# Where block one's coefficient spreads, a Gelu table load and block two's comparisons stand in the expert layer of a two-block network

## The chip, the cores and the metric

The kernel runs on one core of one Trainium2 chip. The metric is the time of one execution of the program on the device, in microseconds (us). All data are fp32.

## The reference, cut to what matters

A network of two blocks is applied to 256 tokens of width 2048. The change concerns only its last part, the retrieval of single-neuron experts. For each token 128 experts (8 heads of 16) are picked out of 16,384. Of each pick a row of `expert_u` is multiplied with the token, the result goes through Gelu and is weighted, and the weighted rows of `expert_v` are added up:

```python
def chunk(args):
    xc, ic, wc = args                                  # 128 tokens, their picks, softmax weights
    a = jnp.einsum('td,ted->te', xc, expert_u[ic])
    a = jax.nn.gelu(a, approximate=False) * wc
    return jnp.einsum('te,ted->td', a, expert_v[ic])
```

Two chunks of 128 tokens make up the 256. The text calls them block one (tk = 0) and block two (tk = 1).

## The kernel before

The last stage handles 256 picks ("rows"), numbers 0 to 127 for block one and 128 to 255 for block two. One row means one expert for each of 128 tokens, one token to a partition.

**Gathers of u.** GpSimd (POOL) issues one indirect transfer of 128 x 2048 fp32 (1 MB) for each row, in order of row number (line 526). Each goes into one of 8 slots once the row that held the slot has been read. Where that row was VectorE's, POOL waits for its product; where it was TensorE's, POOL waits for its transposes (`row_turned`). Row 255 takes the slot of row 244, row 250 that of row 239, row 245 that of row 234, row 240 that of row 229. Since POOL works in order, every later gather is queued behind such a wait, those of v too.

**Products.** VectorE (DVE) multiplies most rows with the tokens and sums (`dot`, line 2345). Every fifth row from 144 to 244 (`TURN_LATE`, 21 rows) goes to TensorE (PE) in its place: `turn_and_dot` transposes it into PSUM (line 1057), ScalarE (ACT) copies it out in two halves (`keep_row`, line 1487), and PE multiplies it (line 1067). DVE reads the diagonal of that product (`read_diagonal`, line 2355) eight rows later in its own order: that of row 244 stands after the product of row 252 and ahead of those of rows 253, 254 and 255.

**Spreads of block one.** For half of the output width (`v_blocks`) the coefficients are spread to a matrix `mix` of tokens by all experts, in 32 groups for each block. A group of block one is made on ACT: eight Abs (line 1463), one Relu (1468), four scaled Copy (1471); then PE forms four outer products (`spread_coefs`, line 1045), and ACT copies them into `mix` (`keep_mix`, line 1477). These groups follow the 21 TensorE rows in the program order of both engines: after its own row, each has those groups that `spreads_after(n)` gives, ACT making the next group ahead of the copy of the one before. With 21 rows the counts are 1, 2, 1, 2, ... and 2 on the last two rows, 239 and 244.

**Hand-over.** After the last row ACT does `keep_mix` of group 31, `keep_picks(1)` (line 1445, which signals `turned_kept` 3), `dots_gelu(1)` (line 1450), and, when DVE has multiplied by the softmax weights (`coefficients(1)`, line 2361) and PE has transposed the result, `keep_coefs(1)` (line 1454, `turned_kept` 4). The Exp of block two (`gate_exp(1)`, line 1441) stands between rows 219 and 224 (`EXP_AT` is 222).

**The burst of block two.** Then 32 groups for block two: DVE marks the comparisons of a group (`one_hots`, line 2383, two buffers, so group g waits for the spread of group g - 2), ACT weighs them (`weigh_hot`, line 1527), PE spreads them (line 1045), ACT copies. Between two comparisons DVE adds one gathered v row (`v_add`, line 2370 for the first, 2373 for others). The v rows come through POOL in order (line 538, 0.5 MB each, five slots in the burst); rows 4, 9, ..., 39 are added by PE (`add_row`, line 1095) after groups 2 and 3, 6 and 7 and so on. The program of SP waits for all 64 spreads before it loads the third block of `v_blocks` (line 460), and the dense products (line 1104) follow. After the burst everything is the reading of v rows and v blocks until the end.

Of the kernel before, what the change touches and what calls it, by code (L numbers as in the profile page):

```python
# [24 lines left out]
P = 128  # L25
# [196 lines left out]
def build(nc, xT, ctxT, consts, conds, vecs, weights, first, ada, keysT, wsT, bs, peer_u, v_rows, v_blocks, out):  # L222
    x_kept = nc.dram_tensor("x_kept", (P, 2 * D), F32).ap()
    with ExitStack() as ctx:
# [121 lines left out]
        def spreads_after(n):  # L346

            late = pe_rows_before(2 * NSLOT) - pe_rows_before(NSLOT + SEL)
            i = pe_rows_before(n) - pe_rows_before(NSLOT + SEL)
            return range(P // 4 * i // late, P // 4 * (i + 1) // late)  # L350

        def u_slot(n):
            s = ROW_SLOT[n]
# [788 lines left out]
        def _(act):  # L1142
# [295 lines left out]
            def gate_exp(tk):  # L1438
                act.wait_ge(gexp_in, tk + 1)
                g = gate_w[:, tk * P:(tk + 1) * P]  # L1440
                nc.scalar.activation(g, g, ACT.Exp).then_inc(gexp_out, 1)
# [33 lines left out]
            def keep_mix(tk, g):  # L1475
                act.wait_ge(spread, tk * (P // 4) + g + 1)
                nc.scalar.activation(mix[tk][:, :, 4 * g:4 * g + 4, :],  # L1477
                                     G[g % 2][:, :].rearrange("p (t a j) -> p a t j", t=4, a=P // FREED), ACT.Copy).then_inc(mix_in, 1)
# [28 lines left out]
            for n in range(NSLOT + SEL, 2 * NSLOT):  # L1507
                if on_pe(n):
                    keep_row(n)
                    for g in spreads_after(n):  # L1510
                        one_hots(g)
                        if g > 0:
                            keep_mix(0, g - 1)
                if n == EXP_AT:
                    gate_exp(1)
            keep_mix(0, P // 4 - 1)
            keep_picks(1)
            dots_gelu(1)
# [29 lines left out]
        def _(dve):  # L1548
# [809 lines left out]
            def coefficients(tk):  # L2358

                dve.wait_ge(gelu_done, tk + 1)  # L2360
                step(tt(dots[:, 1, tk, :], dots[:, 0, tk, :], gate_w[:, tk * P:(tk + 1) * P], ALU.mult), on=coef_ready)
# [14 lines left out]
            def one_hots(g):  # L2376

                if g >= 2:
                    dve.wait_ge(spread, P // 4 + g - 1)
                both = hot[1][:, g % 2, :, :].rearrange("p s (k n) -> p s k n", k=4)  # L2380
                where = kept[:, 256:512].rearrange("p (s n) -> p s n", s=2)[:, :, 4 * g:4 * g + 4]
                keys_of_all = C("iota_keys").unsqueeze(1).unsqueeze(1).to_broadcast([P, 2, 4, P])
                V_.tensor_tensor(both, keys_of_all, where.unsqueeze(3).to_broadcast([P, 2, 4, P]),
                                 ALU.is_equal).then_inc(hot_marked, 1)
# [5 lines left out]
            for n in range(2 * NSLOT):  # L2390
                if not on_pe(n):
                    dot(n)
                for m in PE_ROWS:
                    if READ_BEHIND[m] == n:
                        read_diagonal(m)
                if parts < 8 * HEADS and (n % 2 == 1 if n < SEL else n % 4 == 0):
                    pick_part(parts)
                    parts += 1
                    if parts % (4 * HEADS) == 0:
                        shares[n + 12] = parts // (4 * HEADS) - 1  # L2400
                if n in shares:
                    share_picks(shares[n])
                if n == NSLOT + SEL - 1:
                    coefficients(0)
            coefficients(1)
            dve.wait_ge(turned_kept, 4)
            dve.wait_ge(mix_in, P // 4)
            in_burst = [n for n in range(P // 4 + len(V_ON_PE)) if n not in V_ON_PE]
            for g in range(P // 4):
                one_hots(g)  # L2410
                v_add(in_burst[g])

            def finish_gathered(tk):

# [141 lines left out]
```

## Time and profile before

| what | value |
|---|---|
| median of 3 runs | 3021.34 us |
| lowest and highest run | 3015.57 and 3021.46 us |
| span of the profiled execution | 3016.0 us |
| PE busy in it | 2695.6 us (89%) |
| DVE busy in it | 2225.4 us (74%) |
| ACT busy in it | 604.3 us (20%) |
| bytes moved in it | 943.17 MB, mean 313 GB/s |

The span is that from the first to the last instruction of one execution; it lies 0.4 us above the fastest run and 5.3 us below the median. Busy shares are means over stages of very different kinds, and the part that the change touches is only the stretch from about 2200 us to 2564 us.

### The profile page before, as it was taken

What the parts mean: (1) busy time and instruction counts of PE and PEld (TensorE: products, weight loads), DVE (VectorE), ACT (ScalarE), POOL (GpSimd) and SP (SyncE); (2) the same over time, 40 slices, a digit from 0 to 9 for tenths busy, and PEclk for the clock granted to TensorE, in tenths of its full rate; (3) what the DMA queues carried; (4) which work ended last, traced back from release to release, by engine and by line L of the source; (5) the groups of instructions that cost most, each with busy time, mean ns of one, the idle gap of its engine ahead of it and who ended that gap; (6) DMA issues with size and microseconds to landing.
All of it is one profiled execution on the core that took longest, in us unless ns stands there. A gap on an engine that the chain in (4) does not pass through costs nothing.

```text
span 3016.0 us, 30033 instructions
## 1 busy us (share of the span) xinstructions
PE 2695.6 (89%) x11380; PEld 2092.8 (69%) x11380; DVE 2225.4 (74%) x3027; ACT 604.3 (20%) x1263; POOL 927.4 (31%) x732
## 2 busy tenths in 40 slices
PE   5899899999999999999999999676676667999997
PEld 4788678856487688667856688666666655666665
DVE  8979665787896727722667858999999979556666
ACT  1012131020010021012100021122267777000000
POOL 0100000100000101000000003777776777566664
PEclk9999999999999999999999999888787779999999
DMA  8993357968777833322776859999999998999998
GB/s 358 364 374 140 122 214 306 414 267 352 308 318 297 315 112 113 135 102 96 319 279 253 330 207 421 416 421 421 417 417 421 415 399 259 402 415 414 414 414 349
DMA packets 148164, 943.17 MB, mean 313 GB/s; under 512 B 16448, under 2 KB 16448, under 8 KB 50752
## 3 DMA queue, kind: packets, MB, share of 16 engines
q0 software_dynamic: 102528, 612.41, 50.7%
q1 hardware_dynamic: 44352, 320.66, 27.3%
q10 hardware_dynamic: 1152, 8.32, 0.7%
q8 instruction: 85, 1.39, 0.2%
q14 instruction: 47, 0.39, 0.0%
HBM read 937.14 MB, written 4.19 MB: 312 GB/s over the span
## 4 chain that ended last, share of the span: by engine, by line
PE 51%; DMA 19%; DVE 13%; ACT 7%; POOL 5%; issue 4%; DVEq 0%; SPq 0%; ACTq 0%
PE G L554 28%; PE M L801 6%; DMA acc<-v_rows,proj 6%; DMA mix<-v_rows,proj 4%; DMA aring<-ada 4%; PE B L801 3%; DVE proj L1871 3%; DMA vec<-peer_u,proj 3%; ACT vec L1463 2%; DVE aring L1594 2%; POOL acc L538 2%; PE M L1057 2%; DVE vec L2373 2%; PE G L801 2%; POOL aring L526 1%
## 5 line engine op out<-in xcount | busy, mean ns | idle before, releaser
L554 PE MATMUL G<-h,ring 128*128 128x256 f32 x3328 | 737.8, 383 | 11.3 <-ACT h L1195 11.3
L554 PEld LDWEIGHTS G<-h,ring 128*128 128x128 f32 x3328 | 636.8, 192 | 103.6 <-issue 16.3
L511 POOL DMA_DIRECT2D aring<-ada x200 | 105.8, 529 | 1442.6 <-DVE mods L1594 1421.7
L1594 DVE CUSTOM_DVE_ANT_0 aring<-aring,acc,vec 128x2048 f32<-128x2048 f32 x168 | 390.9, 2350 | 53.5 <-DMA aring<-ada 50.3
L554 PE MATMUL G<-proj,ring 128*128 128x256 f32 x1568 | 345.8, 383 | 0.9 <-DVE proj L2191 0.9
L554 PEld LDWEIGHTS G<-proj,ring 128*128 128x128 f32 x1568 | 300.4, 192 | 44.6 <-issue 3.3
L1104 PE MATMUL M<-sq,mix 128*128 128x512 f32 x688 | 301.4, 594 | 0.0
L526 POOL DMA_INDIRECT aring<-peer_u,proj x130 | 236.9, 1822 | 190.7 <-DVE dots L2345 87.6
L1104 PEld LDWEIGHTS M<-sq,mix 128*128 128x128 f32 x688 | 203.7, 297 | 89.2 <-ACT mix L1477 0.7
L2345 DVE CUSTOM_DVE_ANT_0 aring<-sq,aring 128x2048 f32<-128x2048 f32 x104 | 236.7, 2291 | 36.3 <-DMA aring<-peer_u,proj 23.7
L2373 DVE SCALAR_TENSOR_TENSOR vec<-acc,dots,vec 128x1024 f32<-128x1024 f32 x149 | 191.4, 1284 | 94.0 <-DMA acc<-v_rows,proj 83.5
L538 POOL DMA_INDIRECT acc<-v_rows,proj x151 | 206.3, 1366 | 111.7 <-DVE vec L2373 76.5
L526 POOL DMA_INDIRECT ring<-peer_u,proj x109 | 194.4, 1784 | 63.5 <-issue 34.0
L2345 DVE CUSTOM_DVE_ANT_0 ring<-sq,ring 128x2048 f32<-128x2048 f32 x84 | 191.0, 2290 | 5.1 <-DMA ring<-peer_u,proj 4.2
L1146 ACT ACTIVATE proj<-G 128x256 f32<-128x256 f32 (+1 forms) x120 | 46.2, 385 | 630.7 <-PE G L554 630.7
L1487 ACT ACTIVATE acc<-M 128x1024 f32<-128x1024 f32 x102 | 102.7, 1023 | 282.0 <-PE M L1057 281.4
L1104 PE MATMUL M<-proj,mix 128*128 128x512 f32 x336 | 148.0, 593 | 0.7 <-DMA proj<-v_blocks 0.7
L1067 PE MATMUL B<-h,acc 128*128 128x128 f32 x960 | 123.7, 291 | 11.4 <-ACT acc L1487 11.0
L1104 PEld LDWEIGHTS M<-proj,mix 128*128 128x128 f32 x336 | 99.7, 297 | 45.5 <-DMA proj<-v_blocks 1.4
L1067 PEld LDWEIGHTS B<-h,acc 128*128 128x128 f32 x960 | 121.5, 209 | 13.8 <-issue 13.1
L1045 PE MATMUL G<-vec 128*128 128x128 f32 x256 | 51.3, 362 | 86.5 <-ACT vec L1471 86.5
L1057 PE MATMUL M<-cst,ring 128*128 128x128 f32 x400 | 76.4, 371 | 56.2 <-DMA ring<-peer_u,proj 56.2
(462 smaller groups left out, 3691.9 us busy)
## 6 DMA issues: line engine op xcount, KB each, us to landing
ring<-weights SPq DMA_DIRECT2D x217, 1024.0 KB, 5.2
aring<-ada POOLq DMA_DIRECT2D x200, 1024.0 KB, 7.3
sq<-v_blocks SPq DMA_DIRECT2D x43, 1024.0 KB
proj<-v_blocks SPq DMA_DIRECT2D x21, 1024.0 KB
ring<-first SPq DMA_DIRECT2D x16, 1024.0 KB, 6.6
acc<-v_rows,proj POOLq DMA_INDIRECT x151
aring<-peer_u,proj POOLq DMA_INDIRECT x130
acc<-conds ACTq DMA_DIRECT2D x2, 1024.0 KB, 6.8
```

Of the source, the lines that this page charges most:

```text
L511: pool.dma_start(aring[:, n % SLOTS, :], ada[a]).then_inc(ada_in[n % SLOTS], 16)
L526: pool.indirect_dma_start(u_slot(n), None, peer_u, where).then_inc(u_in[ROW_SLOT[n]], 16)
L538: pool.indirect_dma_start(v_slots[V_SLOT[n]], None, v_rows, where).then_inc(v_in[V_SLOT[n]], 16)
L554: mm = nc.tensor.matmul(bank[:, 0:TOK], lhsT=ring[:, slot, weights_at + t * P:weights_at + (t + 1) * P], rhs=rhs[:, t, :], start=(t == ord ...
L801: mm = nc.tensor.matmul(banks[n], lhsT=tokens, rhs=columns, start=(k == 0), stop=(k == 7))
L1057: mm = nc.tensor.transpose(M[:, j * P:(j + 1) * P], u_slot(n)[:, j * P:(j + 1) * P], ident)
L1067: mm = nc.tensor.matmul(O[k % 2][:, 0:P], lhsT=turned_row[:, j * P:(j + 1) * P], rhs=tokens, start=(j == 0), stop=(j == DT - 1))
L1104: mm = nc.tensor.matmul(M[:, tk * HALF + half * 512:tk * HALF + (half + 1) * 512], lhsT=mix[tk][:, j // FREED, :, j % FREED], rhs=blocks[j ...
L1487: nc.scalar.activation(turned_row[:, half * 1024:(half + 1) * 1024], M[:, half * 1024:(half + 1) * 1024], ACT.Copy).then_inc(row_kept, 1)
L1594: V_.tensor_tensor_reduce(out=tile, in0=tile, in1=vector, scale=1.0, scalar=bias, op0=ALU.mult, op1=ALU.add, accum_out=column).then_inc(ad ...
L2345: V_.tensor_tensor_reduce(out=u_slot(n), in0=sq[:, tk * D:(tk + 1) * D], in1=u_slot(n), scale=1.0, scalar=0.0, op0=ALU.mult, op1=ALU.add, ...
L2373: V_.scalar_tensor_tensor(out=y, in0=v_slots[V_SLOT[n]], scalar=c, in1=y, op0=ALU.mult, op1=ALU.add).then_inc(v_added, 1)
```

## The change

Three edits. `spreads_after` deals the 32 groups of block one over the first 20 of the 21 late TensorE rows; the last row, 244, has none after it. ACT runs a one-element Gelu right behind the Exp of block two. On DVE the first two comparisons of block two are made after the last product and ahead of `coefficients(1)`, as soon as the picks are kept (`turned_kept` 3), and inside the burst the comparison of group g + 2 stands directly behind the addition of group g (before, behind that of group g + 1).

```diff
             late = pe_rows_before(2 * NSLOT) - pe_rows_before(NSLOT + SEL)
             i = pe_rows_before(n) - pe_rows_before(NSLOT + SEL)
-            return range(P // 4 * i // late, P // 4 * (i + 1) // late)
+            upto = lambda rows: min(P // 4 * rows // (late - 1), P // 4)
+            return range(upto(i), upto(i + 1))
...
                 if n == EXP_AT:
                     gate_exp(1)
+                    nc.scalar.activation(small[:, 1:2], small[:, 0:1], ACT.Gelu)
...
+            dve.wait_ge(turned_kept, 3)
+            one_hots(0)
+            one_hots(1)
             coefficients(1)
-            dve.wait_ge(turned_kept, 4)
             dve.wait_ge(mix_in, P // 4)
             in_burst = [n for n in range(P // 4 + len(V_ON_PE)) if n not in V_ON_PE]
             for g in range(P // 4):
-                one_hots(g)
                 v_add(in_burst[g])
+                if g + 2 < P // 4:
+                    one_hots(g + 2)
```

The counts of groups after the 21 rows become 1, 2, 1, 2, 2 four times over and 0 after row 244.

## Rows read from the trace of the kernel before

**Rows 1.** Stretches: time, then busy us (instructions) by engine, granted clock, DMA share, GB/s.
```profile
core 0: us, PE busy (x) PEld busy (x) DVE busy (x) ACT busy (x) POOL busy (x), PEclk, DMA share, GB/s
...
2300.00:2400.00 100.00, 71.37 (x472) 68.64 (x471) 96.29 (x173) 72.64 (x168) 69.03 (x39) 0.79 1.01 420
2400.00:2466.00 66.00, 45.54 (x275) 43.73 (x276) 53.84 (x58) 48.85 (x114) 51.26 (x27) 0.72 1.01 415
...
2479.00:2563.00 84.00, 60.27 (x308) 40.57 (x307) 75.88 (x66) 61.07 (x172) 58.52 (x40) 0.94 0.81 265
2563.00:2700.00 137.00, 136.34 (x318) 93.67 (x317) 78.85 (x62) 0.60 (x1) 79.91 (x64) 1.00 1.01 407
2700.00:3016.00 316.00, 297.76 (x694) 205.65 (x693) 208.54 (x165) 0.00 (x0) 193.51 (x148) 0.98 0.98 398
```

**Rows 2.** Timeline of PE: start, length, engine, line, operation [idle before <-releaser]. Rows 149 and 244.
```profile
2209.26 3.20 PE L1057 MATMUL M<-cst,ring 128*128 128x128 f32 x16 [0.79 <-DMA ring<-peer_u,proj]
...
2462.31 3.62 PE L1057 MATMUL M<-cst,aring 128*128 128x128 f32 x16
2465.72 3.78 PE L1067 MATMUL B<-sq,acc 128*128 128x128 f32 x32
```

**Rows 3.** Timeline of ACT: first copies of rows 229, 234, 239, 244; two groups' starts.
```profile
2420.78 1.02 ACT L1487 ACTIVATE acc<-M 128x1024 f32<-128x1024 f32 x1 [2.91 <-PE M L1057]
...
2422.97 2.43 ACT L1463 ACTIVATE vec<-cst 128x128 f32<-128x128 f32 x8
...
2428.28 2.43 ACT L1463 ACTIVATE vec<-cst 128x128 f32<-128x128 f32 x8
...
2437.09 1.02 ACT L1487 ACTIVATE acc<-M 128x1024 f32<-128x1024 f32 x1 [3.40 <-PE M L1057]
...
2447.84 1.02 ACT L1487 ACTIVATE acc<-M 128x1024 f32<-128x1024 f32 x1 [2.78 <-PE M L1057]
...
2464.26 1.02 ACT L1487 ACTIVATE acc<-M 128x1024 f32<-128x1024 f32 x1 [3.39 <-PE M L1057]
```

**Rows 4.** Timeline of DVE: product of row 245, diagonal of row 244, product of row 255.
```profile
2451.46 2.29 DVE L2345 CUSTOM_DVE_ANT_0 aring<-sq,aring 128x2048 f32<-128x2048 f32 x1 [2.65 <-DMA aring<-peer_u,proj]
...
2471.08 0.28 DVE L2355 CUSTOM_DVE_ANT_0 att<-B,cst 128x128 f32<-128x128 f32 x1
...
2476.30 2.29 DVE L2345 CUSTOM_DVE_ANT_0 aring<-sq,aring 128x2048 f32<-128x2048 f32 x1 [0.19 <-DMA aring<-peer_u,proj]
```

**Rows 5.** Timeline of POOL: the gather of row 255.
```profile
2466.20 0.94 POOL L526 DMA_INDIRECT aring<-peer_u,proj  x1 [4.17 <-PE M L1057]
```

**Rows 6.** Timeline of ACT: the Exp's table load and the first copy of row 224.
```profile
2406.66 1.28 ACT L1441 ACT_TABLE_LOAD   x1
...
2410.04 1.02 ACT L1487 ACTIVATE acc<-M 128x1024 f32<-128x1024 f32 x1 [1.77 <-PE M L1057]
```

**Rows 7.** Groups of ACT by line, 2165 to 2490 us: Gelu's table loads (busy, mean ns).
```profile
L1450 ACT ACT_TABLE_LOAD x2 | 2.6, 1283 | 13.3 <-DVE dots L2355 13.3
```

**Rows 8.** Timeline of all engines, from the last product to the third comparison.
```profile
2482.77 0.29 DVE L2361 TENSOR_TENSOR dots<-dots,proj 128x128 f32<-128x128 f32 x1 [4.17 <-ACT dots L1450]
...
2483.62 0.28 ACT L1454 ACTIVATE cst<-G 128x128 f32<-128x128 f32 x1 [0.89 <-PE G L1035]
...
2485.31 1.28 ACT L1527 ACTIVATE proj<-proj,cst 128x128 f32<-128x128 f32 x4 [1.41 <-DVE proj L2383]
...
2488.77 1.22 DVE L2383 TENSOR_TENSOR proj<-cst 128x1024 f32<-128x1024 f32 x1 [0.56 <-PE G L1045]
```

**Rows 9.** Timeline inside the burst: a spread, and two comparisons that follow each other.
```profile
2500.44 1.22 DVE L2383 TENSOR_TENSOR proj<-cst 128x1024 f32<-128x1024 f32 x1
...
2500.69 1.16 PE L1045 MATMUL G<-proj 128*128 128x128 f32 x8 [1.17 <-ACT proj L1527]
...
2502.77 1.22 DVE L2383 TENSOR_TENSOR proj<-cst 128x1024 f32<-128x1024 f32 x1
```

**Rows 10.** Waits in the burst, 2484 to 2563 us: total us, times, longest.
```profile
PE B L1095 <- DMA proj<-v_rows,proj: 3.2, 4, 1.3
```

## The prediction

> **What bounds the kernel now.** I read the table of stretches first, then the timelines of PE, ACT, DVE and POOL around 2200 to 2564 us, last the waits of the burst. [rows 1] say that up to 2466 us the transfers run at 415 to 420 GB/s with a share of 1.01, that the burst from 2479 to 2563 us falls to 265 GB/s, and that afterwards 398 to 407 GB/s are back until the end. The bytes behind the burst are given, so the end moves by as much as the end of the burst moves; the 84 us burst is where time can be won or lost.
>
> Full transfers before the burst do not mean that transfers alone set its start. The reader is to see two lags. PE waited 0.79 us for row 149 to land, so there it had caught up with the data; row 244 it began at 2462.31 [rows 2], though VectorE had taken up row 245, requested after it, at 2451.46 [rows 4]. The data lay there for at least 10.9 us. PE and ACT form a closed circle: PE transposes, ACT copies and makes groups, PE spreads, and only then transposes the next row. From row 229 on, first copies start at 2420.78, 2437.09, 2447.84 and 2464.26 [rows 3]: 16.3 and 16.4 us for a row with two groups, 10.75 for one with one. Second, the slots: the gather of row 255 stood 4.17 us until row 244 was transposed [rows 5]. So at the last row the circle and the transfers are about level. The diagonal of row 244 was ready at 2465.72 + 3.78 = 2469.50 [rows 2] and was read at 2471.08 [rows 4]: 1.6 us to spare.
>
> **The groups on twenty rows.** No work is added or removed, but all 32 groups now stand ahead of row 244, and only 30 did. Rows 219 to 239 take 1, 2, 1, 2, 2 in place of 2, 1, 2, 1, 2, and summed from row 144 two more lie before row 244. One group more costs the circle 5.31 us by ACT's work alone (2428.28 - 2422.97, [rows 3]) or, by the intervals, 16.42 - 10.75 = 5.67. I take 5.6, hence 11.2 us (10.6 to 11.3). What hid these two groups before was the last products of VectorE; that cover is gone. Row 244's product is ready at 2469.50 + 11.2 = 2480.7 rather than 2469.50. VectorE is in order: behind its read of that diagonal (0.28) are the products of rows 253, 254 and 255 (2.29 each, [rows 4]). Last product: 2480.7 + 0.28 + 6.87 = 2487.9, before it was 2476.30 + 2.29 = 2478.59. That is **+9.3 us** (8.4 to 9.4). Row 255 does not come later than that: its gather waits for row 244's transposes, done at about 2465.7 + 11.2 = 2476.9, and the 10.1 us from issue to product in the old trace (2466.20 to 2476.30, [rows 4, 5]), in a fuller queue, would end at 2487.0 against a turn at 2485.6; this is the larger by 1.4 at worst, which I keep for the range. The gathers of rows 235 to 250 wait likewise on rows 224 to 239, in POOL's order; so do v rows 2 and later, behind the last row's product, but the first v row is needed only after 2490. SP's two early blocks wait with it and have over 10 us before their use.
>
> **The Gelu table.** Block two's Gelu has one of the two loads of line 1450, 1.28 us each [rows 7]. No others stand in that stretch, though 30 groups of Abs, Relu and Copy run between; so the moved load lasts. At the Exp it adds 1.28 us and at most as much again for one element. ACT stands idle for 1.77 us there, waiting for PE [rows 6], so I take 0; behind it in ACT's queue is the copy of row 224, and without that cover the circle would lose 1.3. At its old place the load's end matters only beside the comparisons below. The Trainium skill (ScalarE: Activation LUTs, What ACT_TABLE_LOAD costs) puts a switch at 2.66 us, 1.28 for the load and 1.38 for a drain. The trace shows the 1.28 and no drain beside it; by the page a load at the old place would end 0.2 us behind the two comparisons below (2.44), by the row ahead of them.
>
> **The first two comparisons.** From the last product to the first weighing on ACT it was 2485.31 - 2478.59 = 6.7 us [rows 8]. Now: two comparisons 2 x 1.22 [rows 9], during which ACT does the Gelu of one small tile, then the multiplication 0.29, then to the end of the copied coefficients 2483.90 - 2483.06 = 0.84, and 0.1: 3.7 us. That is **-3.0 us** (-1.3 if only the table load goes, -4 at most). The third comparison waits for the first spread, 2488.77 - 2485.31 = 3.5 us behind the weighing before and after. So it is at +6.3.
>
> **The order in the burst.** VectorE's work for a pair stays, 2502.77 - 2500.44 = 2.33 us, and it is the pace [rows 9]. But v rows now come free one pair later measured against the comparisons, since only the addition of group g stands ahead of comparison g + 2. POOL is in order, so the rows that PE adds after every fourth group are requested 2.33 us later, and PE already waits for them, 3.2 us in four waits [rows 10]. Behind that wait in PE's queue is the next spread, which the comparison two groups on needs. The comparison has 2502.77 - 2501.85 = 0.9 us of slack [rows 9]. A held comparison holds the additions behind it and gives the next request the same lead back, so I halve: (2.33 - 0.9) / 2 = 0.7, seven times: **+4.9 us**. The trace cannot show this order; the bounds are 0 (an early comparison hides it, and the few waits of VectorE itself are too small for a gain) and 7 x 2.33 = 16.3. I stay near the low end, for the existing waits are short.
>
> **The sum.** +9.3 - 3.0 + 4.9 = +11.2 us. The profiled span of 3016.0 becomes 3027.2; on the median, 5.3 above it, 3021.34 + 11.2 = **3032.5**.
>
> **The rivals.** (a) The landing of rows, not the circle, sets the last product, and the added groups fill time in which PE would wait for data. Then the last product stays at 2478.6, the 3.0 us are gained, and with a steady burst the time is 3018.3. The point is whether row 244 lands after the circle could have reached it. For it speak 420 GB/s and the 0.19 us that row 255's product waited for its landing [rows 1, 4]; against it the 10.9 us that row 244 lay there. The Trainium skill (Perfetto Trace Analysis, Identifying the Most-Contended Engine) has one optimise the engine with the highest use, here the transfers; by that rule groups moved on ACT and PE would leave the last product where it is, as in this rival. The 10.9 us speak against it. (b) The requests of PE's v rows cost their full 2.33 us each time: +6.3 + 16.3 = +22.6, 3043.9. For it speaks that PE waits already; against it the lead given back. (c) The Gelu load comes again at its old place since something unloads the table. Then the circle or the hand-over has 1.3 more and the rest is as forecast; rows 7 speak against it.
>
> **How the numbers follow.** My forecast gets 0.68, its own range +5.4 to +16; (a) 0.17, (b) 0.10, (c) and what I do not see 0.05. A measurement of this kernel tells about 0.2%, 6 us, from no change. The forecast is slower by that in nine of ten cases (0.61), (b) always (0.10), (c) mostly; (a) lies within it, now and then faster. That makes slower 0.74, same 0.20, faster 0.06. The range goes from rival (a)'s 3018 to 3040, which takes in the forecast's bounds and leaves out most of (b) and half of (a).
>
> **What would show it.** Right: the first copy of row 244 near 2475.5 instead of 2464.26 with its diagonal read straight after PE is done; VectorE idle before that read; the last product near 2488; no load at line 1450 for block two; 3.7 us from the last product to the first weighing; PE's waits for v rows at line 1095 growing from 3.2 us; the last copy of the burst some 11 us later, and the tail as long as before. Wrong: a last product near 2478, or row 244 begun as soon as it lands; a burst whose pairs stay at 2.33 us with waits at line 1095 as short as before; a tail that is shorter by what the burst lost.

## The result and the profile after

The changed kernel takes 3033.78 us (median of eleven runs, 3025.98 to 3040.40) and the kernel before 3021.34 (eleven runs beside them): ratio 1.0037, with a 95% interval of 1.0025 to 1.0049, or 11.2 us slower (7.6 to 14.8); the two medians differ by 12.4. The forecast was 3032.5 and slower. The profiled span grew from 3016.0 to 3027.0 us. So the sum came true; two of its terms did not, and one of its reasons was wrong.

Lines of the new file stand one further than the old ones from 350 on, and two further from 1517 on. ScalarE (ACT) in the timeline of the changed kernel, with the columns start, length, engine, line, operation and [idle before <-releaser]: the Exp, the first copy of row 244, the Gelu, the first weighing, the last copy of the burst.

```profile
2412.34 1.28 ACT L1442 ACT_TABLE_LOAD   x1
2413.64 0.31 ACT L1442 ACTIVATE proj<-proj 128x128 f32<-128x128 f32 x1
2413.97 1.28 ACT L1517 ACT_TABLE_LOAD   x1
2415.26 0.20 ACT L1517 ACTIVATE small<-small 128x1 f32<-128x1 f32 x1
2415.37 1.92 ACT L1488 ACTIVATE acc<-M 128x1024 f32<-128x1024 f32 x2
...
2472.50 1.03 ACT L1488 ACTIVATE acc<-M 128x1024 f32<-128x1024 f32 x1 [3.39 <-PE M L1058]
...
2485.19 0.31 ACT L1451 ACTIVATE dots<-dots 128x128 f32<-128x128 f32 x1 [6.42 <-DVE dots L2347]
...
2488.51 1.28 ACT L1529 ACTIVATE proj<-proj,cst 128x128 f32<-128x128 f32 x4
...
2574.37 0.60 ACT L1478 ACTIVATE mix<-G 128x512 f32<-128x512 f32 x1 [4.19 <-PE G L1046]
```

The Gelu has no table load in front of it any more; the load stands at the Exp, and the copy of row 224 behind it starts at once, where before it had waited 1.77 us for TensorE [rows 6]. Row 244 is copied at 2472.50 in place of 2464.26 [rows 3]. VectorE (DVE) in the same timeline: the read of the diagonal of row 244, the product of row 255, the two early comparisons, the coefficients, the third comparison.

```profile
2478.16 0.29 DVE L2357 CUSTOM_DVE_ANT_0 att<-B,cst 128x128 f32<-128x128 f32 x1 [5.53 <-PE B L1068]
...
2482.87 2.28 DVE L2347 CUSTOM_DVE_ANT_0 aring<-sq,aring 128x2048 f32<-128x2048 f32 x1
...
2485.08 2.35 DVE L2385 TENSOR_TENSOR proj<-cst 128x1024 f32<-128x1024 f32 x2
2487.35 0.28 DVE L2363 TENSOR_TENSOR dots<-dots,proj 128x128 f32<-128x128 f32 x1
...
2491.97 1.22 DVE L2385 TENSOR_TENSOR proj<-cst 128x1024 f32<-128x1024 f32 x1 [3.55 <-PE G L1046]
```

VectorE now stands 5.53 us until row 244's diagonal is there (no wait in [rows 4]), and the last product ends at 2482.87 + 2.28 = 2485.15 instead of 2478.59. From there the first weighing (2488.51) is 3.4 us away and was 6.7 [rows 8]. The waits from 2485 to 2580 us (engine, tile and line, releaser: us, times, longest) answer to [rows 10], and the table of stretches to [rows 1] (the columns are named there), here cut at the ends of the stages; of the kernel before, the stretches of the same rows and of the burst stand below:

```profile
DVE proj L2385 <- PE G L1046: 10.6, 6, 3.5
PE B L1096 <- DMA proj<-v_rows,proj: 9.2, 6, 2.5
```
```profile
2205.70:2485.15 279.45, 181.26 (x1202) 172.96 (x1200) 247.35 (x400) 206.56 (x480) 180.36 (x108) 0.77 0.98 402
...
2491.97:2574.37 82.40, 64.53 (x295) 45.32 (x295) 72.91 (x62) 55.98 (x159) 57.26 (x38) 0.86 0.78 242
2574.37:3027.00 452.63, 433.74 (x1010) 299.09 (x1008) 286.66 (x226) 0.59 (x1) 271.69 (x212) 0.98 0.99 401
```
```profile
2210.80:2478.60 267.80, 181.31 (x1198) 173.22 (x1197) 247.41 (x395) 204.37 (x476) 197.33 (x108) 0.77 1.01 417
...
2488.80:2563.10 74.30, 56.86 (x295) 38.05 (x295) 71.45 (x61) 55.35 (x158) 56.12 (x38) 0.99 0.81 260
```

TensorE (PE) waits 9.2 us for v rows in the burst, where it waited 3.2. The transfers run at 242 GB/s in the burst and at 402 ahead of the last product; in the kernel before they ran at 260 and 417.

One thing must be known to compare profiles here: all kernels run the same instructions up to row 149 (those that turn a row ahead differ there by the place of one spread), yet fourteen profiled executions reached its first copy between 2202.9 and 2217.6 us. So the lengths of stages are compared below, not moments. The stages are: *rows*, from the first copy of row 149 to the end of the last product; *hand-over*, from there to the third comparison; *burst*, from there to the start of its last copy; *tail*, to the end of the span. The last column is worked out from the table of stretches of each kernel, cut at the same points: the time that the transfers would have saved had they run at 415 GB/s throughout, the sum of length x (1 - GB/s / 415). In all kernels the four stages move 315 to 316 MB, which would take some 760 us at that rate; so the column is the length of the four stages less 760 us, good to a microsecond or two since the rates are whole numbers. It says where time is lost and names no cause.

| kernel | rows | hand-over | burst | tail | together | lost by transfers |
|---|---|---|---|---|---|---|
| before | 267.8 | 10.2 | 74.3 | 452.9 | 805.2 | 44.5 |
| before, second profile | 270.6 | 12.1 | 73.9 | 453.0 | 809.7 | 49.7 |
| Gelu table only | 270.7 | 10.7 | 75.1 | 457.4 | 813.9 | 53.9 |
| comparisons only | 271.6 | 10.4 | 82.9 | 453.5 | 818.4 | 58.6 |
| twenty rows only | 282.2 | 6.4 | 75.1 | 454.5 | 818.2 | 57.9 |
| changed, old order in the burst | 281.4 | 6.8 | 74.2 | 452.9 | 815.4 | 55.5 |
| **changed kernel** | 279.5 | 6.8 | 82.4 | 452.6 | 821.3 | 59.6 |
| changed + sixth v buffer | 282.3 | 6.8 | 78.1 | 452.2 | 819.4 | 59.4 |
| changed + PE's v rows later | 281.4 | 6.8 | 74.9 | 458.7 | 821.8 | 61.8 |
| changed + row turned ahead | 267.9 | 6.8 | 83.6 | 453.9 | 812.2 | 51.5 |
| changed + both moves in PE's queue | 267.4 | 6.8 | 74.3 | 454.9 | 803.4 | 43.6 |
| before + row turned ahead | 267.2 | 6.4 | 76.2 | 454.6 | 804.4 | 44.9 |
| all repairs together | 267.4 | 6.8 | 73.4 | 453.3 | 800.9 | 41.3 |
| before + row turned ahead + sixth buffer | 267.4 | 6.4 | 73.9 | 450.7 | 798.4 | 38.1 |

### The profile page after: what moved, and what is told of

It reads as the page before. It is cut to its first block, busy times and chain, and to the rows that moved or that the text cites. A ratio compares the mean times of both kernels' runs of the same rounds, so it can differ in the third digit from the quotient of the medians.

```text
span 3027.0 us, 30034 instructions
## 1 busy us (share of the span) xinstructions
PE 2694.0 (89%) x11380; PEld 2092.9 (69%) x11380; DVE 2224.7 (73%) x3027; ACT 604.7 (20%) x1264; POOL 908.3 (30%) x732
## 4 chain that ended last, share of the span: by engine, by line
PE 49%; DMA 20%; DVE 16%; ACT 7%; issue 4%; POOL 4%; DVEq 0%; SPq 0%; ACTq 0%
PE G L555 25%; PE M L802 6%; DMA acc<-v_rows,proj 6%; DMA aring<-ada 4%; DMA mix<-v_rows,proj 3%; PE B L802 3%; DVE proj L1873 3%; DMA proj<-v_rows,proj 3%; ACT vec L1464 2%; DVE aring L1596 2%; DVE vec L2375 2%; DMA aring<-peer_u,proj 2%; DMA vec<-peer_u,proj 2%; PE M L1058 2%; PE G L802 2%
## 5 line engine op out<-in xcount | busy, mean ns | idle before, releaser
L555 PE MATMUL G<-h,ring 128*128 128x256 f32 x3328 | 740.2, 384 | 11.5 <-ACT h L1196 11.5
L527 POOL DMA_INDIRECT aring<-peer_u,proj x130 | 228.5, 1757 | 214.0 <-DVE dots L2347 80.4
L2347 DVE CUSTOM_DVE_ANT_0 aring<-sq,aring 128x2048 f32<-128x2048 f32 x104 | 236.6, 2290 | 31.1 <-DMA aring<-peer_u,proj 20.7
L539 POOL DMA_INDIRECT acc<-v_rows,proj x151 | 199.7, 1323 | 117.1 <-DVE vec L2375 87.5
L1147 ACT ACTIVATE proj<-G 128x256 f32<-128x256 f32 (+1 forms) x120 | 46.3, 386 | 632.8 <-PE G L555 632.8
L1068 PEld LDWEIGHTS B<-h,acc 128*128 128x128 f32 x960 | 124.0, 212 | 15.4 <-issue 14.8
L1058 PE MATMUL M<-cst,ring 128*128 128x128 f32 x400 | 74.9, 366 | 56.6 <-DMA ring<-peer_u,proj 56.6
```

The lines of the kernel that those rows point to most:

```text
L527: pool.indirect_dma_start(u_slot(n), None, peer_u, where).then_inc(u_in[ROW_SLOT[n]], 16)
L539: pool.indirect_dma_start(v_slots[V_SLOT[n]], None, v_rows, where).then_inc(v_in[V_SLOT[n]], 16)
L555: mm = nc.tensor.matmul(bank[:, 0:TOK], lhsT=ring[:, slot, weights_at + t * P:weights_at + (t + 1) * P], rhs=rhs[:, t, :], start=(t == ord ...
L1058: mm = nc.tensor.transpose(M[:, j * P:(j + 1) * P], u_slot(n)[:, j * P:(j + 1) * P], ident)
L1068: mm = nc.tensor.matmul(O[k % 2][:, 0:P], lhsT=turned_row[:, j * P:(j + 1) * P], rhs=tokens, start=(j == 0), stop=(j == DT - 1))
L2347: V_.tensor_tensor_reduce(out=u_slot(n), in0=sq[:, tk * D:(tk + 1) * D], in1=u_slot(n), scale=1.0, scalar=0.0, op0=ALU.mult, op1=ALU.add, ...
```

## The experiments

Two readings stood against each other after the result. One: the change loses by its row split (the circle of TensorE and ScalarE) and by its order in the burst (requests that come late), and wins a little at the hand-over. The other: the landings or VectorE's own work set these stages, and the three edits act together in another way. The first four kernels take the change apart.

**Twenty rows only.** The kernel before with the new split alone:

```
-            return range(P // 4 * i // late, P // 4 * (i + 1) // late)
+            upto = lambda rows: min(P // 4 * rows // (late - 1), P // 4)
+            return range(upto(i), upto(i + 1))
```

> The kernel before with the first edit alone: the 32 groups of block one on 20 of the 21 late rows; Gelu load and burst as before. Theory (ACT and PE take turns and carry row 244 later): first copy of row 244 about 8 us later than the old 2464.3, last product near 2485 rather than 2478.6, then the full table load on the path (1.28 us), first weighing about 4.2 us behind the last product, third comparison about 4 us later than the old 2488.8, burst as long as before (74.3 us from the third comparison to the last copy), whole execution about +4 us. Rival (the landing of rows sets the last product): last product at 2478.6 as before, and the time unchanged or a little less.

Measured: ratio 1.0016 (1.0002 to 1.0030), +4.8 us. The rows stage takes 282.2 us, 14.4 more than in the first profile of before (the expected moments, 2478.6 to 2485, meant some 6.5 more), and the burst 75.1, about as long as before. The surprise is the hand-over. ScalarE's timeline of this kernel, around the Gelu:

```profile
2484.84 1.28 ACT L1451 ACT_TABLE_LOAD   x1
2491.24 0.31 ACT L1451 ACTIVATE dots<-dots 128x128 f32<-128x128 f32 x1 [5.12 <-DVE dots L2346]
...
2494.13 1.28 ACT L1528 ACTIVATE proj<-proj,cst 128x128 f32<-128x128 f32 x4 [1.41 <-DVE proj L2384]
```

Here the table is still loaded at the Gelu and the comparisons stand in their old place, yet the first weighing is 2494.13 - 2491.20 = 2.9 us behind the last product (which ended at 2491.20), 0.4 us less than in the changed kernel. The load comes 6.4 us ahead of its Gelu: it did not wait for the Gelu's operand, and ScalarE had nothing else to do. So the hand-over was won by the split, not by the other two edits; the expected 4.2 us were a miss.

**Gelu table only.** The kernel before and the one new line, `nc.scalar.activation(small[:, 1:2], small[:, 0:1], ACT.Gelu)` at the Exp.

> The kernel before with the second edit alone: a one-element Gelu behind the Exp of block two. Theory: no load at the Gelu of block two, the hand-over 1.3 us shorter, the copy of row 224 not later by more than 1 us, whole execution -1 us, that is within what can be measured. Rival (the load at the Exp is not covered and is carried on by ACT and PE to the last row): the last copy of block one's groups 1.3 to 1.6 us later, and nothing gained.

ScalarE's and VectorE's timelines of this kernel: the copy that the last spread releases, the copy of the turned picks, the Gelu, the coefficients.

```profile
2477.97 0.60 ACT L1477 ACTIVATE mix<-G 128x512 f32<-128x512 f32 x1 [1.69 <-PE G L1045]
2479.41 0.38 ACT L1445 ACTIVATE cst<-G 128x256 f32<-128x256 f32 x1 [0.84 <-PE G L1029]
2479.69 0.30 ACT L1450 ACTIVATE dots<-dots 128x128 f32<-128x128 f32 x1
```
```profile
2480.03 0.29 DVE L2362 TENSOR_TENSOR dots<-dots,proj 128x128 f32<-128x128 f32 x1 [4.68 <-ACT dots L1450]
```

The last product had ended at 2475.34. In the old split ScalarE, not VectorE, is last: it still makes the groups that stand behind row 244, and the Gelu is behind these in its queue. From the end of the last group's copy (2478.57) to the coefficients are 1.46 us. In the kernel before they were 2.88 (the copy ended at 2479.89; coefficients in [rows 8]). So the edit saves 1.4 us as long as the split is the old one, as expected. The ratio, 0.9986 (0.9974 to 0.9999), is 4.2 us faster (0.3 to 7.9); the interval takes in the 1.4, and the profile doesn't show where more should come from. The rival expected the last group 1.3 to 1.6 us later, and by the first profile of before it is: it ended 3.2 us behind the last product here and 1.3 there. But in the second profile of before, without the edit, it is 3.2 us too, and the rows stage is as long as here. Beside that profile the whole hand-over is 1.4 us shorter (10.7 against 12.1), so the load at the Exp isn't what made the group late.

**Comparisons only.** The kernel before with the edits of VectorE's queue: two comparisons ahead of the coefficients, and in the loop

```
-                one_hots(g)
                 v_add(in_burst[g])
+                if g + 2 < P // 4:
+                    one_hots(g + 2)
```

> The kernel before with the third edit alone: two comparisons ahead of the coefficients, the later ones two groups ahead; groups on 21 rows and the Gelu load as before. Theory (the loss in the burst comes from the order there): last product at 2478.6 as before, third comparison within 1 us of the old 2488.8, from there to the last copy of the burst 82 us as in the changed kernel rather than 74, waits of PE for v rows near 9 us rather than 3, whole execution +7 to +8 us. Rival (the longer burst of the changed kernel comes from its later start, with other transfers then in flight): burst 74 to 76 us, and the time within 2 us of before.

Measured: ratio 1.0028 (1.0013 to 1.0043), +8.5 us; burst 82.9 us, hand-over 10.4. TensorE's waits for v rows in the burst:

```profile
PE B L1095 <- DMA proj<-v_rows,proj: 9.1, 7, 2.5
```

**The changed kernel with the old order in the burst.** The two early comparisons stay; from group 2 on a comparison stands ahead of the product again:

```
-                v_add(in_burst[g])
-                if g + 2 < P // 4:
-                    one_hots(g + 2)
+                if g >= 2:
+                    one_hots(g)
+                v_add(in_burst[g])
```

> The changed kernel with one thing undone: inside the burst the comparison of a group stands right ahead of its addition again (the first two stay ahead of the coefficients). Theory (order of the burst costs 8 us, the rows 6.6, the hand-over gives 3.3 back): third comparison as in the changed kernel, 3 us later than before; from there to the last copy 73 to 75 us; waits of PE for v rows 2 to 4 us; whole execution +2 to +3 us against before, 8 us less than the changed kernel. Rival: burst 82 us, time as the changed kernel, +11 us.

Measured: ratio 1.0020 (1.0008 to 1.0032), +6.0 us, 5 below the changed kernel where 8 were expected. Its burst takes 74.2 us and TensorE waits

```profile
PE B L1096 <- DMA proj<-v_rows,proj: 2.0, 4, 0.7
```

The order in the loop makes the 8 us of the burst: they come when it is added to the kernel before, and go when it is taken from the changed one. The next four kernels ask what it does, and what binds the rows.

**One row turned ahead.** The changed kernel, with TensorE's function for a late row cut in two, and row n + 5 transposed ("turned") ahead of the last spread of row n (the cut itself, the loop's head and the first row, which is turned ahead of the loop, not shown):

```
-                    turn_and_dot(n)
-                    for g in spreads_after(n):
-                        spread_coefs(0, g)
+                dot_row(n)
+                groups = list(spreads_after(n))
+                for g in groups[:-1]:
+                    spread_coefs(0, g)
+                if n != TURN_LATE[-1]:
+                    turn_row(n + TURN_LATE.step)
+                for g in groups[-1:]:
+                    spread_coefs(0, g)
```

> The changed kernel with one difference: among the late rows TensorE turns row n+5 ahead of the last spread matmuls of row n instead of after them, so ScalarE finds its copies ready when it ends the spreads. Theory: the late rows of the changed kernel are bound by the circle of TensorE and ScalarE; in three runs with the new split rows 149 to 244 took 267 to 270 us, in three with the old 253 to 258, and the diagonal of row 244 was read after a wait of 4.6 to 5.5 us. With the circle opened, ScalarE's wait for M of about 3.4 us ahead of each late row goes, rows 149 to 244 take 250 to 258 us, the diagonal of row 244 is read without a wait or with one under 2 us, the last product is bounded by the landing of its row and ends 7 us sooner. First weighing still 3 to 4 us behind the last product; third comparison to last copy of the burst still 82 us. Total 6 to 8 us below the changed kernel: +3 to +5 us against before. Rival: the spreads' own time on ScalarE (5.3 us each) binds, not the order: rows 149 to 244 stay at 265 to 270 us and the total at +9 to +12 us.

Measured: ratio 0.9985 (0.9971 to 0.9999), 4.5 us faster than before, or some 16 below the changed kernel, more than the 6 to 8 expected. The rows stage takes 267.9 us. TensorE's and then ScalarE's timeline of this kernel, at row 244:

```profile
2446.49 3.37 PE L1058 MATMUL M<-cst,aring 128*128 128x128 f32 x16 [1.65 <-DMA aring<-peer_u,proj]
```
```profile
2449.32 1.92 ACT L1502 ACTIVATE acc<-M 128x1024 f32<-128x1024 f32 x2
...
2476.12 0.31 ACT L1465 ACTIVATE dots<-dots 128x128 f32<-128x128 f32 x1 [21.16 <-DVE dots L2361]
```

Now TensorE waits for row 244 to land, ScalarE finds its copy ready, and is idle for 21 us ahead of the Gelu. The circle is open and the transfers set the pace: 418 GB/s over the rows stage. The burst, 83.6 us, is as slow as in the changed kernel. How the circle had held the transfers back, GpSimd's (POOL's) waits show: a gather into the slot of a late row is requested only when TensorE has transposed that row. Most of its waits for transposes in the rows stage (us, times, longest), in the changed kernel and in this one:

```profile
POOL aring L527 <- PE M L1058: 34.9, 7, 8.0
```
```profile
POOL aring L527 <- PE M L1058: 0.6, 2, 0.3
```

With those for the slots of `ring` they are 46.3 us in the changed kernel, 6.3 in the first profile of before and 31.1 in its second.

**The same in the kernel before.**

> The kernel before with TensorE turning one late row ahead, nothing else. In the kernel before, the last product stands at the landing of its row (or up to 2.2 us behind it), and the last spread ends 1.3 to 3.2 us behind the last product. If the landings bound the rows of before, row 244 cannot come sooner and the total stays within 2 us of before (0 to -2). Rival: ScalarE's waits of 2.9 to 3.5 us for M at each of twenty rows set the pace of the whole late stage also in before: rows 149 to 244 fall from 253 to 258 us to below 245 us and the total by more than 5 us.

Measured: ratio 0.9971 (0.9961 to 0.9982), 8.8 us faster. Both figures of the rival came true: rows 149 to 244 took 2446.5 - 2206.1 = 240.4 us, and the total fell by more than 5. The theory, a total within 2 us, was wrong; what is left of it is that the rows stage ended where the landings end it, at 267.2 us, little below the 267.8 of the first profile of before (the second, below, has 270.6). The hand-over fell to 6.4 us, because the last groups were made in time. That is the whole hand-over gain of the change, with none of its edits.

**A sixth v buffer.** The changed kernel with one more buffer for the v rows below 96, the half of `vec` that is idle then (its count, its semaphore and a wait on POOL not shown):

```
+BURST_SLOTS = 1
+        v_slots += [vec[:, HALF:D]]
```

> The changed kernel with a sixth buffer for the v rows of the burst (for rows below 96; the half of vec that is idle then). Theory: the burst grew from 74.3 us (third comparison to last copy) to 82.4 us because in the new order the DVE row gives its buffer back one comparison later, so that TensorE's rows are requested later and land late; with one more buffer a row is requested one row earlier, TensorE's waits for v rows fall from 9.2 us back to 2 to 4 us, the burst to 74 to 76 us, and the total to +3 to +4 us against before. Rival: not the buffers but the order itself, comparison and product taking turns on VectorE and ScalarE, stretches the burst: it stays at 81 to 83 us whatever lands, and the total at +10 to +12 us.

Measured: ratio 1.0015 (1.0002 to 1.0028), +4.5 us. The total is near what was expected, but the burst doesn't account for it: it fell only to 78.1 us, 4.3 below the changed kernel, where the total is 6.7 below by the runs (with an uncertainty of some 5 us) and the four stages together only 1.9. So the buffer takes away half of the loss, and TensorE still waited for v rows:

```profile
PE B L1102 <- DMA acc<-v_rows,proj: 4.4, 2, 2.6
PE B L1102 <- DMA proj<-v_rows,proj: 2.4, 1, 2.4
PE B L1102 <- DMA vec<-v_rows,proj: 0.3, 1, 0.3
```

**TensorE's v rows one group later.** The changed kernel; the two halves of a v row stand behind groups 3 and 4 of every four instead of 2 and 3, so that they have the old distance to VectorE's products (the last half, behind group 31, not shown):

```
-                if g % 4 >= 2:
-                    add_row(g // 4, g % 4 - 2)
+                if g % 4 == 3:
+                    add_row(g // 4, 0)
+                if g % 4 == 0 and g > 0:
+                    add_row(g // 4 - 1, 1)
```

> The changed kernel with TensorE's products of the v rows (two halves for every fourth group) one group later in its queue, nothing else. In the new order of the burst VectorE's product of a row, and so the release of its buffer and the next requests in GpSimd's queue, comes one group later beside TensorE's row; this puts TensorE's row one group later too, so that the two stand to each other as in the old order, though every spread keeps the new one. Theory: the 8 us that the burst grew are TensorE's waits for rows requested too late. Then its waits for v rows fall from 9.2 us to 2 to 4, the burst (third comparison to last copy) from 82.4 to 74 to 76 us, and the total is 5 to 8 us below the changed kernel, +3 to +6 us against before. The sixth buffer brought the burst only to 78.2 us, so the rival is open: half of the loss is the order of comparison and product on VectorE itself; then the burst stays at 78 us or above and the total at +7 or above.

The waits of the burst, and the stretches of burst and tail in this kernel:

```profile
DVE proj L2388 <- PE G L1046: 5.4, 4, 3.5
PE B L1096 <- DMA proj<-v_rows,proj: 0.7, 2, 0.4
```
```profile
2492.79:2567.65 74.86, 59.57 (x292) 44.02 (x291) 72.27 (x61) 55.73 (x158) 52.45 (x37) 0.89 0.77 251
2567.65:3026.00 458.35, 434.93 (x1012) 300.23 (x1012) 287.84 (x227) 0.60 (x1) 271.60 (x214) 0.98 0.99 398
```

The burst is back at 74.9 us and TensorE's waits for v rows are all but gone, so the theory of its cause holds: the order itself costs the burst nothing once TensorE's rows stand at the old distance. But the total didn't follow: ratio 1.0036 (1.0020 to 1.0052), no faster than the changed kernel. The tail took 458.7 us instead of 452.6. The burst had become shorter at 251 GB/s: it moved 74.86 x 251 = 18.8 MB, and the slow one 82.4 x 242 = 19.9 MB. The 1.1 MB left over are 2.8 us at 415 GB/s, and the tail, which runs at 398 to 403 GB/s in all kernels, had to carry them. That is not quite half of the 6.1 us by which the tail grew. Half a row of TensorE's work, about 1 us, also moved from ahead of the last spread to behind it. The rest stays open: the kernel with the Gelu edit alone, whose burst nobody touched, has a tail of 457.4 us too, so tails differ by some microseconds from one profile to the next.

**All three edits and both moves in TensorE's queue.**

> All three parts of the change as they are, with the two moves in TensorE's queue: a late row turned one ahead, and the burst's v rows one group later. Rows 149 to last product 267 to 268 us as in the three kernels that turn ahead, last product to third comparison 6.8 us, burst 74 to 76 us: by the sum 7.5 us below the kernel that only turns ahead, -10 to -12 us against before. If the burst stays at 78 us or more: -8 or less.

Measured: ratio 0.9983 (0.9972 to 0.9994), 5.1 us faster; expected were 10 to 12. Its profile has the expected stages (267.4, 6.8 and 74.3, together 803.4 against 812.2 with the turning alone), but by the runs the two ratios are all but the same (0.9983 and 0.9985). This stays open: one profile is one execution (this one was the slowest of its twelve runs and the latest of all to reach row 149, at 2217.6 us), and the runs speak for a small gain from the second move, or none.

**All repairs together**: the changed kernel with the old order in the burst, a row turned ahead, and the sixth buffer.

> The changed kernel with the comparisons of the burst in the old order from group 2 on, TensorE turning one late row ahead, and the sixth v buffer. Expected by adding up: rows 149 to 244 as in the old split or shorter (250 to 258 us), last product to first weighing 3 to 3.5 us as in the new split (6.7 before), third comparison to last copy 74 to 75 us or, if the sixth buffer helps, 72 to 74; total -2 to -5 us against before. Rival: with the rows early the landing sets the last product, so the split wins nothing, and the hand-over is the same 6.7 us: within 1 us of before.

Measured: 3009.78 us, ratio 0.9965 (0.9952 to 0.9978), 10.6 us faster than before, where -2 to -5 were expected and the rival said within 1 us. Hand-over and burst came as added up (first weighing 3.4 us behind the last product, burst 73.4); the rows were quicker than the 250 to 258 us of the sum, 240.7 from row 149 to row 244.

**The same two repairs without the change**: the kernel before, a row turned ahead, the sixth buffer.

> The kernel before with TensorE turning one late row ahead and the sixth v buffer: none of the three parts of the change. If the turning alone ends ScalarE's circle, the split, the early table load and the early comparisons have nothing left to give: row 149 to last product 267 to 268 us, last product to third comparison 6.4 us (0.4 less than with the early comparisons, which stand ahead of the coefficients on VectorE), burst 73 to 75 us, total -10 to -12 us against before, the same as the kernel that has all of them. Rival: the new split still wins the hand-over that it won in the change (3.3 us): then this one is 3 us slower than that one, -7 to -8.

Measured: 3009.05 us (3002.26 to 3015.40), ratio 0.9962 (0.9948 to 0.9976), 11.5 us faster (7.3 to 15.7). ScalarE's timeline of this kernel:

```profile
2463.70 0.60 ACT L1497 ACTIVATE mix<-G 128x512 f32<-128x512 f32 x1 [1.68 <-PE G L1051]
...
2469.10 1.28 ACT L1470 ACT_TABLE_LOAD   x1 [3.58 <-DVE dots L2375]
2476.31 0.31 ACT L1470 ACTIVATE dots<-dots 128x128 f32<-128x128 f32 x1 [5.93 <-DVE dots L2365]
```

Even in the old split the last group is done 2476.26 - 2464.30 = 12 us ahead of the end of the last product, and the load lies in idle time. With the row turned ahead none of the three edits of the change has anything left to win. This and the kernel with all repairs beat both given kernels.

**The kernel before, profiled again.** The one profile of before showed a rows stage as short as the kernels that turn ahead (267.8 us), though turning ahead won 8.8 us by the runs.

> The kernel before, profiled a second time, nothing changed. Turning a late row ahead won 9 us in the comparison of times, though the stages of its profile (row 149 to the end, 804.4 us) are as long as those of the one profile of before (805.2). Theory: that profile was one in which the rows happened to keep up with the landings; in another the circle of TensorE and ScalarE falls behind, as in the two kernels with the same split (270.7 and 271.6 us): row 149 to last product 269 to 273 us, the diagonal of row 244 read after a wait of 0.5 to 2.5 us, row 149 to the end 808 to 816 us. Rival: the profile was typical: 267 to 268.5 us, no wait, 804 to 807.

Measured: 270.6 us, and the diagonal of row 244 was waited for:

```profile
2475.30 0.29 DVE L2355 CUSTOM_DVE_ANT_0 att<-B,cst 128x128 f32<-128x128 f32 x1 [1.57 <-PE B L1067]
```

So [rows 4], where that diagonal had 1.6 us to spare, show the favourable case: in three of four profiles of the old split VectorE waits there (1.35, 2.24, 1.57 us). From row 149 to the end the second profile takes 809.7 us, within the expected 808 to 816; beside it the row turned ahead is worth 5.3 of the 8.8 us that the runs show.

## Why the prediction was right, and where it wasn't

**The sum.** +11.2 us forecast; +11.2 measured by the ratio, +12.4 between the medians, +11.0 between the two spans. That it agrees so closely is luck, for the agreement is better than the steps: the terms measured by stages are +11.7 for the rows, -3.4 for the hand-over and +8.1 for the burst, 16.4 together with a tail that is 0.3 shorter, 16.1 against the first profile of before. Against its second they are +8.9, -5.3, +8.5 and -0.4 for the tail, 11.6 with the exact lengths (821.3 - 809.7). Of the 16.1 us, 5.1 don't show in the spans, since the changed kernel reached row 149 that much earlier (2205.7 against 2210.8); for the same reason the first copy of row 244 and the last product lay 3 us ahead of the moments that the prediction named. By the runs, the three edits made alone add up to 4.8 - 4.2 + 8.5 = +9.1, each uncertain by about 4 us.

**The groups on twenty rows**, forecast +9.3. The mechanism is right: two more groups in the circle, 11.2 us for row 244. From the first copy of row 149 to that of row 244 the five kernels with the new split and the old queue of TensorE took 266.8 to 270.2 us, mean 269.0, and the four profiles with the old split 253.5 to 258.3, mean 257.1: 11.9. The step that failed is the slack: 1.6 us for the diagonal were deducted as if they were always there. They belonged to one execution; the rows stage grew from a mean of 270.2 to one of 281.4, by 11.2. (By the prediction's own terms its lower bound of 8.4 is 8.7: 10.6 us in place of 11.2.)

**The Gelu table**, forecast 0 at the Exp. Right: the copy of row 224 started 0.11 us behind the start of the one-element Gelu, with no idle time left over. The Trainium skill (ScalarE: Activation LUTs, What ACT_TABLE_LOAD costs) adds 1.38 us of drain to the 1.28 of a load. In the changed kernel 0.02 us lie between the end of the Exp's load and the Exp, and 0.02 between the Exp and the next load; no drain shows, and the measurement decides. What I said of the old place was wrong: I let the load begin there at the last product, with only the two comparisons to hide it. It costs 1.4 us while ScalarE is last; with the new split it ran 6.4 us ahead of its Gelu, in idle time, so this edit has nothing to win beside the new split.

**The first two comparisons**, forecast -3.0; the stage fell by 3.4. The size was right and the reason wrong. The step that failed is the list of what stood between last product and first weighing: I took the table load and the two comparisons. ScalarE's timeline of the kernel before, behind the last product (2478.59):

```profile
2479.29 0.60 ACT L1477 ACTIVATE mix<-G 128x512 f32<-128x512 f32 x1 [1.69 <-PE G L1045]
2480.73 0.38 ACT L1445 ACTIVATE cst<-G 128x256 f32<-128x256 f32 x1 [0.84 <-PE G L1029]
2481.13 1.28 ACT L1450 ACT_TABLE_LOAD   x1
```

What stood there was the copy of the last group, which ended 1.3 us behind the last product, then the copy of the picks (1.2 us with its wait), then the load (1.3 us): 3.8 us, as much as lies between the 6.7 of the kernel before and the 2.9 of the new split alone. Moving the groups ahead of row 244 took all three away, so this gain belongs to the split, which I had charged with +9.3 alone. The comparisons themselves cost: with them the hand-over is 6.8 us, without them 6.4, for they stand ahead of the coefficients on VectorE.

**The order in the burst**, forecast +4.9 with bounds of 0 and 16.3; +8.1 (82.9 and 82.4 against 74.3). The chain was right, as the shift of TensorE's rows shows: with it the waits go from 9.2 to 0.7 us and the burst to 74.9. Mis-sized was the loss for each row. I halved 1.4 us seven times; the runs show few long waits instead, six of up to 2.5 us.

**That the end moves by as much as the end of the burst** was the first premise, and it held for the change (the tail was 452.6 us against 452.9). As a rule it fell: the shift of TensorE's rows shortened the burst by 7.5 us and lengthened the tail by 6.1, of which the bytes explain 2.8. Since all kernels move the same bytes, what must be added up is all four stages, or the transfer time lost in them, the last column of the table: 38 to 45 us in the four fastest kernels, 55 to 62 in the six that are slower than before.

**The rivals.** (a), that the landings set the last product, was wrong for the change, as forecast, but right as a limit: the five kernels that turn a row ahead all end the rows stage at 267.2 to 267.9 us. The Trainium skill (Perfetto Trace Analysis, Identifying the Most-Contended Engine) has one work on the most used resource first, here the transfers. The runs agree in part: the transfers are the limit that the kernels with a row turned ahead reach (418 GB/s in the rows stage), but what kept the changed kernel from it (402 GB/s) was the order of TensorE's queue, an engine that is busy 65% of that stage. (b), the full price of late requests, was too high by half. (c) didn't happen: no load came back.

## What to carry to other kernels

When two engines hand work to and fro in a closed circle, look first for an instruction that the one can run ahead of its last wait: moving each late row's transposes ahead of one spread won 8.8 us in the kernel before, and left the three edits of this change without an object. A gain at a hand-over belongs to whichever engine is last there, so name that engine from the timeline before charging any operation with it. And where a later stage runs at the limit of the transfers, count the bytes of a stage that became shorter: what it didn't move, the later stage has to.

## What the runs showed that I had not expected

**TensorE's clock inside the circle.** Two stretches of the changed kernel, each the 3.4 us ahead of a late row's first copy, and TensorE's spreads and transposes there:

```profile
2436.50:2439.90 3.40, 2.13 (x19) 2.13 (x20) 3.40 (x3) 1.76 (x6) 3.10 (x2) 1.00 0.98 383
2452.40:2455.80 3.40, 3.40 (x18) 3.40 (x18) 2.79 (x3) 0.03 (x1) 0.00 (x0) 0.50 1.01 424
```
```profile
2437.77 1.16 PE L1046 MATMUL G<-vec 128*128 128x128 f32 x8 [1.82 <-ACT vec L1472]
2438.77 1.91 PE L1058 MATMUL M<-cst,aring 128*128 128x128 f32 x16
...
2451.95 2.07 PE L1046 MATMUL G<-vec 128*128 128x128 f32 x8 [4.02 <-ACT vec L1472]
2453.82 3.62 PE L1058 MATMUL M<-cst,ring 128*128 128x128 f32 x16
```

At a granted clock of 1.00 (2.4 GHz) the 16 transposes take 1.91 us, at 0.50 (1.2 GHz) 3.62. Ahead of the slow ones TensorE had waited 4.02 us for ScalarE, ahead of the fast ones 1.82; but after waits of 4.15 us the sixteen took anything from 2.42 to 3.62 us in the same trace, so the wait alone doesn't tell. The transposes stand in the circle. The two profiles of the kernel before, from the first copy of row 149 to that of row 244 (groups by line: busy us, mean ns):

```profile
L1057 PE MATMUL M<-cst,aring 128*128 128x128 f32 x218 | 41.1, 369 | 0.0
L1057 PE MATMUL M<-cst,ring 128*128 128x128 f32 x88 | 18.1, 391 | 0.0
```
```profile
L1057 PE MATMUL M<-cst,aring 128*128 128x128 f32 x218 | 47.0, 406 | 0.0
L1057 PE MATMUL M<-cst,ring 128*128 128x128 f32 x88 | 17.8, 387 | 0.0
```

The same 306 transposes took 59.2 us in the first and 64.8 in the second, 5.6 more, and the stretch grew by 4.8, from 253.5 to 258.3. So the clock is the likely reason why profiles of the same code differ by some microseconds in the rows stage; no run here changed the clock alone.

**A table load runs ahead of its wait.** In the kernel with twenty rows only it stood 6.4 us ahead of its Gelu, which was waiting for VectorE; and in the kernel before with both repairs 7.2 us. In neither did it lengthen the hand-over, since ScalarE was idle.
